# Softmax scale moved into the query norm weight, maxima negated by the reduction itself

## The chip, the core and the metric

One core of a Trainium2 chip runs the whole decoder step. The metric is the device time of one execution in microseconds (us). A core has a TensorE (PE: matmuls, and PEld: its weight loads), VectorE (DVE), ScalarE (ACT), GpSimd (POOL) and SyncE (SP, which here issues most DMAs). Each runs its own instruction stream in order, and they wait for each other on semaphores.

## What is computed

Two layers of a decoder, for one prompt of 512 tokens and for eight short sample sequences of 8 tokens. Layer 0 is a state-space mixer and a feed-forward block, then shared keys and values are made; layer 1 is a differential attention over them and a second feed-forward block. The two attentions, cut to what matters here:

```python
q = rms_norm((h @ w_q).reshape(bsz, L, N_HEADS, 2, HEAD_DK), q_norm)
# prompt, for each block of 128 queries:
s = jnp.einsum('bqhmd,bkhmd->bhmqk', qi, k) * ATTN_SCALE        # ATTN_SCALE = 64 ** -0.5 = 1/8
s = jnp.where(kpos[None, :] <= qpos[:, None], s, -jnp.inf)
p = jax.nn.softmax(s, axis=-1)
w = p[:, :, 0] - lam * p[:, :, 1]
o = jnp.einsum('bhqk,bkhd->bqhd', w, v)
# samples: the same, over 2048 cached keys (16 pages of 128) and the 8 new ones
```

There are 8 heads with two score maps each. `q_norm` is a weight per feature of a head's query, so a factor on it is a factor on every score.

## The kernel before

The step runs as a chain of stages in one program. Dense stages stream weight slabs from memory, split each into two parts of lower precision (ACT and DVE) and multiply on PE. Between the dense stages lie the two attentions.

**Prompt attention.** Eight heads, and in each head four blocks of 128 queries (`i` = 0 to 3) whose rows of scores are 128, 256, 384 and 512 long. For a block, PE computes both score maps into two banks of PSUM (`block_scores`, L837) and signals `s_full`. DVE then does, in `block_max`: add the causal mask `tri` on the diagonal (L2010), take the two row maxima (L2011, a reduction of 128 x 2 x w), and multiply them by minus the scale (L2012), which signals `s_max`. ACT takes the two exponentials with that bias and `scale=SCALE` and sums the rows (`block_exp`, L1402). In `block_weights` DVE inverts the sums (L2019), multiplies one by minus lambda (L2020), scales the second map (L2021) and adds the first (L2022), which signals `w_done`. PE transposes the weights (`block_weights`, L473), DVE copies them out of PSUM (`block_turned`, L2029), and once a head PE multiplies them with the values (`head_values`, L851).

The order is written by hand. On DVE `head_pair` puts `block_max` of the next block ahead of `block_weights` of this one, and `block_turned` of the one before behind it. On PE each block also takes one or two slots of another matrix product (L500), whose slabs SP loads beside the attention. Heads 0 and 1 are unrolled, heads 2 to 5 are two turns of a loop, heads 6 and 7 are unrolled. `step(...)` is an instruction of DVE followed by a wait of DVE for its own completion; instructions without it follow each other with no wait.

**Sample attention.** For each of eight sequences `b`, SP loads 16 pages of keys (`kpg`) and, two sequences later, the 16 pages of its values (`vpg`), 512 KB each, four buffers for either. PE turns a key page (L473), computes scores with it (L904) and multiplies weights with a value page (L948). DVE copies the scores out, 512 at a time, and reduces each copy to a maximum (L2068, L2070). At the end of a sequence come, on DVE, the scores of the 8 new keys (L2076), their maximum (L2077), the maximum of the five partial maxima (L2078), the bias, which is that maximum times minus the scale (L2084, signals `m_ready`), and then in `outputs` the copy of the sequence that is two behind (L2107), for which PE waits before L964 and before the next sequence's transposes. ACT takes the exponential over the whole row in the next sequence (L1442).

**The queries' weight.** `q_norm` lies in column 121 of `vec`. Its one use is `heads(qT, ...)`, where DVE multiplies it and the inverse root into the queries (L2001), after the reciprocal L1996 of the summed squares.

Of the kernel before, what the change touches and what calls it, by code (L numbers as in the profile page):

```python
# [6 lines left out]
ALU = mybir.AluOpType  # L7
ACT = mybir.ActivationFunctionType
# [3 lines left out]
AX_X = mybir.AxisListType.X  # L12
# [53 lines left out]
def yoco_step(nc, a, out):  # L66
    SEQ, D = a["x_prompt"].shape[1:]
    DB, DS = a["x_sample"].shape[:2]
    G, N, PP = a["ssm_b_re"].shape[1:]
    H, DK = a["cache_k"].shape[2], a["cache_k"].shape[4]  # L70
# [12 lines left out]
    assert NCH * CH == T and CH * PP == P  # L83
    C9 = 1 + DB
    SCALE = DK ** -0.5
    LAM_INIT = 0.8 - 0.6 * math.exp(-0.3 * 1)
    QB = SEQ // P
    LAG = 2
    NBUF = LAG + 1
# [60 lines left out]
    vec = keep("vec", [P, 3 * P])  # L150
# [95 lines left out]
    e01 = share("e01", [P, 2, 2, SEQ], 131 * KB)  # L246
    wtT = share("wtT", [P, QB, SEQ], 139 * KB)
    l01 = share("l01", [P, 2, 8], 46 * KB)
# [15 lines left out]
    mq = share("mq", [P, 2, 8], 149 * KB)  # L264
# [6 lines left out]
    ps = nc.alloc_psum_tensor("ps", [P, 8, BANK], F32)  # L271

    with ExitStack() as ctx:
# [6 lines left out]
        def pair(name):  # L280
# [34 lines left out]
        head_in, s_full, s_max, e_done, w_done, wp_turned, wp_copied, pv_full, head_out = sems(  # L315
            "head_in s_full s_max e_done w_done wp_turned wp_copied pv_full head_out")
# [5 lines left out]
        m_ready, e_full, w_ready, w_turned, wt_copied, o_copied, o_turned, o_ready = sems(  # L322
            "m_ready e_full w_ready w_turned wt_copied o_copied o_turned o_ready")
# [729 lines left out]
        def _(act):  # L1053
            A = nc.scalar.activation
            step = Steps(act, act_step)
# [54 lines left out]
            for s in range(CH):  # L1110
                done = A(xch[0:NCH, :, s, :], xcm[0:NCH, s, :].rearrange("c (g q) -> c g q", q=PP), ACT.Copy, scale=ssq[0:NCH, 0, s:s + 1])
# [146 lines left out]
            for r in range(2):  # L1258
                A(hout[0:J, 3 * r, :], ps[0:J, r, 0:P], ACT.Copy)
                done = A(hout[:, 3 * r + 1:3 * r + 3, :].rearrange("p k m -> p (k m)"), ps[:, r, P:3 * P], ACT.Copy)  # L1260
# [117 lines left out]
            for n in range(2 * (QB + 1)):  # L1378
                s, v, i = n % 2, n // (QB + 1), n % (QB + 1)
# [17 lines left out]
            def block_exp(h, i):  # L1397
                w, par = (i + 1) * P, i % 2
                act.wait_ge(s_max, h * QB + (i + 1))
                act.wait_ge(wp_turned, h * QB + (i + 1))  # L1400
                for m in range(2):
                    done = A(e01[:, par, m, 0:w], ps[:, 2 * par + m, 0:w], ACT.Exp, bias=l01[:, par, 2 + m:3 + m], scale=SCALE,  # L1402
                             accum_out=l01[:, par, 4 + m:5 + m])
                done.then_inc(e_done, 1)

# [32 lines left out]
            def weights(b, par):  # L1438

                act.wait_ge(m_ready, b)  # L1440
                q = sc[:, (par - 1) % NBUF]
                A(q, q, ACT.Exp, bias=mq[:, 1, 0:1], scale=SCALE, accum_out=mq[:, 1, 1:2]).then_inc(e_full, 1)  # L1442

            def sequence(b, par, keys=True, soft=True):
                for u in range(PAGES):
# [230 lines left out]
        def _(dve):  # L1676
            TT, TS, STT = nc.vector.tensor_tensor, nc.vector.tensor_scalar, nc.vector.scalar_tensor_tensor
            CP, RED, REC = nc.vector.tensor_copy, nc.vector.tensor_reduce, nc.vector.reciprocal
            step = Steps(dve, dve_step)
# [313 lines left out]
            def heads(src, rows, g, m0):  # L1993

                dve.wait_ge(sums_root, m0 + 1)
                REC(rstd[0:rows, :], rstd[0:rows, :]).then_inc(sums_inv, 1)  # L1996
                for n in range(H):
                    dve.wait_ge(spread, m0 * H + n + 1)
                    b = 4 - 4 * (n % 2) if m0 == 0 else 2 + 4 * (n % 2)
                    t = halves(src[:, n, :])  # L2000
                    STT(t, t, g, ps[:, b:b + 2, 0:HALF], ALU.mult, ALU.mult).then_inc(head_ready, 1)  # L2001

            heads(qT, 2 * H, vec[:, 121:122], 0)

            def block_max(h, i):

                w, par = (i + 1) * P, i % 2
                bank = ps[:, 2 * par:2 * par + 2]
                dve.wait_ge(s_full, h * QB + (i + 1))
                step(TT(bank[:, :, i * P:w], bank[:, :, i * P:w], tri[:, :].unsqueeze(1).to_broadcast([P, 2, P]), ALU.add))  # L2010
                step(RED(l01[:, par, 0:2], bank[:, :, 0:w], AX_X, ALU.max))  # L2011
                TS(l01[:, par, 2:4], l01[:, par, 0:2], -SCALE, None, ALU.mult).then_inc(s_max, 1)  # L2012

            def block_weights(h, i):

# [29 lines left out]
            dve.wait_ge(head_in, 1)  # L2045
            block_max(0, 0)
            head_pair(0, first=True)
            with step.loop(1, H // 2 - 2, 2 * QB * 5) as k:
                head_pair(k)
            head_pair(H // 2 - 1, final=True)  # L2050
            block_turned(H - 1, QB - 1)
# [20 lines left out]
            def new_scores(b, par):  # L2072

                dst = sc[:, par % NBUF, PAGES * P:]
                dve.wait_ge(new_scored, b + 1)
                step(CP(dst, ps[:, 3, 0:CH]))  # L2076
                step(RED(mq[:, 0, 4:5], dst, AX_X, ALU.max))  # L2077
                step(RED(mq[:, 0, 5:6], mq[:, 0, 0:5], AX_X, ALU.max))  # L2078

            def bias(b):  # L2080

                if not isinstance(b, int) or b > 0:
                    dve.wait_ge(e_full, b)
                TS(mq[:, 1, 0:1], mq[:, 0, 5:6], -SCALE, None, ALU.mult).then_inc(m_ready, 1)  # L2084

            def normalize(b, par):

# [39 lines left out]

            sequence(0, 0, vals=False, soft=False)
            sequence(1, 1, vals=False)
            with step.loop(0, (DB - LAG) // NBUF, 5 * NBUF) as i:  # L2130
                for v in range(NBUF):
                    sequence(i * NBUF + (LAG + v), LAG + v)
            sequence(DB, DB, keys=False)
# [38 lines left out]
```

## Time and profile before

| | us |
|---|---|
| median of 3 runs | 2030.5 (2029.11 to 2032.01) |
| the profiled execution, its own time | 2025.17 |
| its span, first to last instruction | 2023.6 |

| engine | busy us | share of the span | instructions |
|---|---|---|---|
| PE | 1853.6 | 92% | 17058 |
| PEld | 1634.1 | 81% | 17058 |
| DVE | 868.1 | 43% | 1472 |
| ACT | 663.2 | 33% | 1090 |
| POOL | 246.0 | 12% | 361 |

The shares are means over stages that have different limits, so a stage has to be read by itself. The granted TensorE clock is 1.0 at 2.4 GHz and 0.5 at 1.2 GHz. A row of the timeline gives the start, the length, the engine, the line, the operation, its output and input with shapes, the number of instructions merged in the row, and in brackets the idle time ahead of it with the work that ended it. A row of the chain of waits gives start, length and what it is; there a piece that another piece follows early is cut at that point.

### The profile page before, as it was taken

Reading aid. Unit: us, or ns where it says so; the run is one execution under the profiler, and the core shown is the slowest. Engines: PE = TensorE matmul, PEld = TensorE weight load, DVE = VectorE, ACT = ScalarE, POOL = GpSimd, SP = SyncE. Lnnn points to the kernel's source line nnn. Section 1 sums busy time; section 2 is a strip of 40 time slices with the busy share of each in tenths; the row PEclk is TensorE's granted clock in tenths of the full one; section 3 lists DMA queues with packets and bytes.
Section 4 is the critical chain, followed back from the end, with each engine's and each line's share of the span. In section 5 each row is a group of like instructions: output and inputs, shape, how many; then the busy total and the mean of one; then the engine's idle time right before and its main releaser. Section 6 shows DMA issues by size and latency. Waiting matters only on the chain.

```text
span 2023.6 us, 43430 instructions
## 1 busy us (share of the span) xinstructions
PE 1853.6 (92%) x17058; PEld 1634.1 (81%) x17058; DVE 868.1 (43%) x1472; ACT 663.2 (33%) x1090; POOL 246.0 (12%) x361
## 2 busy tenths in 40 slices
PE   3997999999999999999787988888769999999998
PEld 1655899999999999996334777667539999999997
DVE  2994245444444333364675222222225544444332
ACT  5341333222222223333334644344122222222212
POOL 3100032000000221393111000000004200000000
PEclk9797999999999999998678999899868999999999
DMA  9776322222222232214343999899851222222222
GB/s 235 247 260 218 101 83 73 84 83 78 78 75 73 83 91 84 83 42 151 111 156 104 308 376 370 330 366 384 322 188 52 75 82 83 83 80 60 82 82 75
DMA packets 245687, 302.95 MB, mean 150 GB/s; under 512 B 10451, under 2 KB 195774, under 8 KB 245438
## 3 DMA queue, kind: packets, MB, share of 16 engines
q1 hardware_dynamic: 241504, 292.14, 43.8%
q10 hardware_dynamic: 3142, 8.11, 1.2%
q8 instruction: 87, 1.43, 0.3%
q0 software_dynamic: 928, 1.06, 0.2%
q14 instruction: 26, 0.21, 0.0%
HBM read 293.89 MB, written 7.37 MB: 149 GB/s over the span
## 4 chain that ended last, share of the span: by engine, by line
PE 35%; SPq 6%; DMA 5%; issue 4%; DVE 2%; ACT 1%; POOL 0%; ACTq 0%; DVEq 0%; POOLq 0%
PE ps L555 23%; PE ps L473 4%; DMA kpg<-in_cache_k 3%; SPq L424 3%; SPq L431 3%; PE ps L799 2%; DMA vpg<-in_cache_v 1%; PE ps L948 1%; PE ps L837 1%; PE ps L788 1%; PE ps L500 1%; PE ps L904 1%; PE ps L851 1%; DVE l L2011 0%; DMA out<-tok 0%
## 5 line engine op out<-in xcount | busy, mean ns | idle before, releaser
L555 PE MATMUL ps<-hr,ws 128*128 128x288 f32 (+1 forms) x5760 | 787.0, 299 | 4.5 <-DVE hr L1900 4.5
L555 PEld LDWEIGHTS ps<-hr,ws 128*128 128x128 f32 x5760 | 782.9, 190 | 7.1 <-DVE hr L1900 5.2
L1882 DVE TENSOR_TENSOR ws<-raw,ws 128x1024 fp32r<-128x1024 f32 x200 | 238.1, 1191 | 534.9 <-ACT ws L1242 534.1
L1242 ACT ACTIVATE ws<-raw 128x1024 fp32r<-128x1024 f32 x200 | 201.5, 1009 | 620.1 <-PE ps L555 559.2
L555 PE MATMUL ps<-gr,ws 128*128 128x288 f32 x2112 | 281.9, 296 | 0.0
L555 PEld LDWEIGHTS ps<-gr,ws 128*128 128x128 f32 x2112 | 281.7, 189 | 0.0
L1436 ACT ACTIVATE kTs<-ps 128x512 f32<-128x512 f32 x256 | 140.0, 596 | 178.4 <-PE ps L473 178.1
L473 PE MATMUL ps<-identz,kpg 128*128 128x128 f32 x1024 | 146.4, 290 | 32.1 <-DMA kpg<-in_cache_k 29.9
L473 PEld LDWEIGHTS ps<-identz,kpg 128*128 128x128 f32 x1024 | 118.5, 148 | 56.8 <-ACT kTs L1436 31.8
L500 PE MATMUL ps<-raw,cond 128*32 128x256 f32 x896 | 88.2, 486 | 32.0 <-DMA raw<-in_w_ada_mix 23.7
L948 PE MATMUL ps<-vpg,wT 128*16 128x128 f32 x2048 | 89.5, 299 | 16.8 <-DMA vpg<-in_cache_v 14.8
L555 PE MATMUL ps<-hg,ws 128*128 128x288 f32 x768 | 101.6, 295 | 3.1 <-DVE mark L1875 3.1
L555 PEld LDWEIGHTS ps<-hg,ws 128*128 128x128 f32 x768 | 101.4, 190 | 3.3 <-issue 3.3
L948 PEld LDWEIGHTS ps<-vpg,wT 128*16 128x16 f32 x2048 | 49.5, 102 | 44.2 <-issue 20.7
L904 PE MATMUL ps<-kTs,qn 128*32 128x128 f32 x2048 | 81.6, 275 | 1.4 <-POOL kn L1649 0.6
L500 PEld LDWEIGHTS ps<-raw,cond 128*32 128x32 f32 x896 | 22.1, 124 | 72.6 <-DMA raw<-in_w_ada_mix 37.6
L1514 POOL TENSOR_TENSOR identz<-x,gain 128x64 f32 (+1 forms) x32 | 10.5, 329 | 576.6 <-DVE x L1972 504.3
L2102 DVE COPY wT<-ps 128x512 f32<-128x512 f32 x32 | 22.1, 692 | 133.1 <-PE ps L473 132.8
L1317 ACT ACTIVATE t<-t,shifts 128x512 f32<-128x512 f32 x44 | 31.8, 724 | 122.7 <-DVE t L1947 122.7
L904 PEld LDWEIGHTS ps<-kTs,qn 128*32 128x32 f32 x2048 | 56.9, 110 | 7.7 <-issue 5.0
L1402 ACT ACTIVATE e<-ps,l 128x128 f32<-128x128 f32 (+3 forms) x64 | 33.2, 524 | 60.9 <-DVE l L2012 60.9
L1954 DVE TENSOR_TENSOR gr<-t,gr 128x576 f32 (+1 forms) x44 | 33.4, 759 | 43.4 <-ACT gr L1320 43.4
(339 smaller groups left out, 1726.7 us busy)
## 6 DMA issues: line engine op xcount, KB each, us to landing
kpg<-in_cache_k SPq DMA_DIRECT2D x128, 512.0 KB, 5.8
vpg<-in_cache_v SPq DMA_DIRECT2D x128, 512.0 KB, 5.9
raw<-in_ffn_w SPq DMA_DIRECT2D x88, 512.0 KB, 3.9
raw<-in_w_ada_mix SPq DMA_DIRECT2D x48, 512.0 KB, 5.4
raw<-in_w_ada_ffn SPq DMA_DIRECT2D x48, 512.0 KB, 4.4
raw<-in_ffn_w SPq DMA_DIRECT2D x48, 384.0 KB, 3.4
raw<-in_w_ada_kv SPq DMA_DIRECT2D x16, 512.0 KB, 5.4
raw<-in_ssm_w_glu SPq DMA_DIRECT2D x16, 512.0 KB, 3.9
```

Source lines behind the costliest of these rows:

```text
L424: page = sp.value_load(pages[0:1, ds(at, 1)], min_val=0, max_val=NPOOL - 1)
L431: sp.dma_start(dst[:, slot].rearrange("p h m -> p (h m)"), a[cache][ds(page, 1)].rearrange(form)).then_inc(ready[slot], 16)
L473: return nc.tensor.transpose(dst, src, ident[0:rows, 0:rows])
L500: last = mm(ps[32 * g:32 * g + 32, b, 0:2 * P], cond[:, k, :], rawk[:, slot, g * 2 * P:(g + 1) * 2 * P], start=(k == 0), stop=(k == KD - 1))
L555: last = mm(ps[:, 4 * s + 2 * tile + h, 0:wide], ws[:, wslot, w, k, :], src[:, k0 + k, v, h * HALF:h * HALF + wide], start=start, stop=(en ...
L799: last = mm(ps[:, b + h, 0:HALF], back[:, n, :], rstd[0:rows, h * HALF:(h + 1) * HALF], start=True, stop=True)
L904: last = mm(ps[32 * g:32 * g + 32, 4 + u // 4 % 2, (u % 4) * P:(u % 4 + 1) * P], qn[:, par % NBUF, h, :], kTs[:, u % 2, h // 4, (h % 4) * ...
L948: last = mm(ps[32 * g:32 * g + HQ, 6, (h // 4) * DV:(h // 4 + 1) * DV], wT[:, u // 4 % 2, (u % 4) * P + h * HQ:(u % 4) * P + (h + 1) * HQ] ...
L1242: A(ws[:, w, 0, 0:nk, :].rearrange("p k n -> p (k n)"), raw[:, slot, 0:nk, :].rearrange("p k n -> p (k n)"), ACT.Copy).then_inc(slab_high, 1)
L1436: A(kTs[:, u % 2, half], ps[:, ((par * PAGES + u) * 2 + half) % 3, :], ACT.Copy).then_inc(kt_ready, 1)
L1882: TT(f(ws[:, w, 1, 0:nk, :]), f(raw[:, slot, 0:nk, :]), f(ws[:, w, 0, 0:nk, :]).bitcast(F32), ALU.subtract).then_inc(raw_done[slot], 1)
L1954: TT(part(gr, k, 1), t2[:, s, :], part(gr, k, 0).bitcast(F32), ALU.subtract).then_inc(g_ready, 1)
```

## The change

`SCALE` (1/8, whose mantissa is that of a power of two) goes from the two exponentials and from the two biases into column 121 of `vec`, with one new instruction of DVE ahead of `heads(qT, ...)`. The scores are then scaled already. The reduction to maxima in `block_max` writes the negated maxima into the place of the bias, and the multiplication behind it is gone. In the sample attention the reduction over five partial maxima moves from `new_scores` to `bias`, behind its wait for `e_full`, writes negated, and takes the place of the multiplication there.

```diff
@@ block_exp, weights (ACT)
-                    done = A(e01[:, par, m, 0:w], ps[:, 2 * par + m, 0:w], ACT.Exp, bias=l01[:, par, 2 + m:3 + m], scale=SCALE,
+                    done = A(e01[:, par, m, 0:w], ps[:, 2 * par + m, 0:w], ACT.Exp, bias=l01[:, par, 2 + m:3 + m],
                              accum_out=l01[:, par, 4 + m:5 + m])
-                A(q, q, ACT.Exp, bias=mq[:, 1, 0:1], scale=SCALE, accum_out=mq[:, 1, 1:2]).then_inc(e_full, 1)
+                A(q, q, ACT.Exp, bias=mq[:, 1, 0:1], accum_out=mq[:, 1, 1:2]).then_inc(e_full, 1)
@@ ahead of heads(qT) (DVE)
+            step(TS(vec[:, 121:122], vec[:, 121:122], SCALE, None, ALU.mult))
             heads(qT, 2 * H, vec[:, 121:122], 0)
@@ block_max (DVE)
-                step(RED(l01[:, par, 0:2], bank[:, :, 0:w], AX_X, ALU.max))
-                TS(l01[:, par, 2:4], l01[:, par, 0:2], -SCALE, None, ALU.mult).then_inc(s_max, 1)
+                RED(l01[:, par, 2:4], bank[:, :, 0:w], AX_X, ALU.max, negate=True).then_inc(s_max, 1)
@@ new_scores, bias (DVE)
                 step(RED(mq[:, 0, 4:5], dst, AX_X, ALU.max))
-                step(RED(mq[:, 0, 5:6], mq[:, 0, 0:5], AX_X, ALU.max))
 
             def bias(b):
 
                 if not isinstance(b, int) or b > 0:
                     dve.wait_ge(e_full, b)
-                TS(mq[:, 1, 0:1], mq[:, 0, 5:6], -SCALE, None, ALU.mult).then_inc(m_ready, 1)
+                RED(mq[:, 1, 0:1], mq[:, 0, 0:5], AX_X, ALU.max, negate=True).then_inc(m_ready, 1)
```

DVE's stream in the unrolled prompt attention, from one block's mask to the copy of another's weights, before (`l_109` holds maxima, biases and sums, `e_107` the exponentials; the number behind L is the line):

```order
L2010 TENSOR_TENSOR ps<-ps,tri 128x2x128 [waits s_full]
L2011 TENSOR_REDUCE l_109<-ps 128x2 [waits dve_step]
L2012 TENSOR_SCALAR l_109<-l_109 128x2 [waits dve_step]
L2019 RECIPROCAL l_109<-l_109 128x2 [waits e_done]
L2020 TENSOR_TENSOR l_109<-l_109,scalars 128x1 [waits dve_step]
L2021 TENSOR_SCALAR e_107<-e_107,l_109 128x256 [waits dve_step]
L2022 SCALAR_TENSOR_TENSOR e_107<-e_107,l_109 128x256 [waits dve_step]
L2029 COPY wtT<-ps 128x128 [waits pv_full,wp_turned]
```

and the same place after the change:

```order
L2012 TENSOR_TENSOR ps<-ps,tri 128x2x128 [waits s_full]
L2013 TENSOR_REDUCE l_109<-ps 128x2 [waits dve_step]
L2020 RECIPROCAL l_109<-l_109 128x2 [waits e_done]
L2021 TENSOR_TENSOR l_109<-l_109,scalars 128x1 [waits dve_step]
L2022 TENSOR_SCALAR e_107<-e_107,l_109 128x256 [waits dve_step]
L2023 SCALAR_TENSOR_TENSOR e_107<-e_107,l_109 128x256 [waits dve_step]
L2030 COPY wtT<-ps 128x128 [waits pv_full,wp_turned]
```

The multiplication and the wait of DVE for the reduction ahead of it are gone, and the reciprocal follows the reduction with only a wait for ACT's exponentials of the block before.

DVE's stream at the end of a sequence in the sample attention's loop, before (`REGISTER_ALU` rows work out the number that a wait compares with):

```order
L2077 TENSOR_REDUCE mq<-sc 128x1 [waits dve_step]
L34 REGISTER_ALU
L2078 TENSOR_REDUCE mq<-mq 128x1 [waits dve_step]
L34 REGISTER_ALU
L2084 TENSOR_SCALAR mq<-mq 128x1 [waits e_full,dve_step]
L2106 REGISTER_ALU
L2107 COPY osb<-ps 128x256 [waits vn_used]
```

and after the change:

```order
L2078 TENSOR_REDUCE mq<-sc 128x1 [waits dve_step]
L34 REGISTER_ALU
L2084 TENSOR_REDUCE mq<-mq 128x1 [waits e_full,dve_step]
L2106 REGISTER_ALU
L2107 COPY osb<-ps 128x256 [waits vn_used]
```

One of four instructions ahead of the copy for PE is gone; the reduction over five values stands where the multiplication stood, with the multiplication's two waits. The streams of the other engines hold the same instructions in the same order.

## Rows read from the trace of the kernel before

**Rows 1.** Busy time by stage: prompt attention, sample attention, the rest behind.

```profile
975.50:1101.50 126.00, 100.54 (x545) 47.94 (x545) 95.26 (x256) 42.52 (x144) 11.86 (x21) 0.76 0.36 117
1101.50:1495.00 393.50, 328.93 (x5608) 258.40 (x5608) 92.81 (x184) 157.53 (x275) 18.21 (x60) 0.91 0.93 344
1495.00:2023.60 528.60, 511.52 (x3660) 497.07 (x3660) 215.12 (x352) 142.63 (x191) 39.00 (x47) 0.97 0.25 74
```

**Rows 2.** The chain of waits in the prompt attention: first, one head's, last L2012.

```profile
977.39 0.18 DVE l L2012
...
1046.51 0.06 DVE l L2012
...
1051.06 1.12 PE ps L473 x4
...
1064.53 0.05 DVE l L2012
```

**Rows 3.** Who waited for whom: engine, line, releaser: us in total, times, longest.

```profile
DVE ps L2010 <- PE ps L837: 13.7, 15, 3.9
DVE rstd L1996 <- ACT rstd L1371: 16.8, 2, 10.1
```

**Rows 4.** Timeline of DVE around L2012 in the loop, and in head 1.

```profile
1045.25 1.23 DVE L2011 TENSOR_REDUCE l<-ps 128x2 f32<-128x1024 f32 x1
1046.51 0.17 DVE L2012 TENSOR_SCALAR l<-l 128x2 f32<-128x2 f32 x1
1046.61 0.17 DVE L2019 RECIPROCAL l<-l 128x2 f32<-128x2 f32 x1
...
1000.95 0.17 DVE L2012 TENSOR_SCALAR l<-l 128x2 f32<-128x2 f32 x1
1001.02 0.16 DVE L2019 RECIPROCAL l<-l 128x2 f32<-128x2 f32 x1
```

**Rows 5.** Timeline of DVE: a reduction with no wait for it behind it.

```profile
1435.27 0.69 DVE L2070 TENSOR_REDUCE mq<-sc 128x1 f32<-128x512 f32 x1
1435.87 0.17 DVE L2076 COPY sc<-ps 128x8 f32<-128x8 f32 x1
```

**Rows 6.** Timeline of heads 6 and 7: the first and the last L2012 there, and the values of head 6's values.

```profile
1077.69 0.17 DVE L2012 TENSOR_SCALAR l<-l 128x2 f32<-128x2 f32 x1
...
1085.90 0.19 PEld L851 LDWEIGHTS ps<-wtT,vh 128*128 128x128 f32 x1 [0.41 <-DVE wtT L2029]
...
1091.16 0.17 DVE L2012 TENSOR_SCALAR l<-l 128x2 f32<-128x2 f32 x1
```

**Rows 7.** Timeline at the end of a sequence, and DVE's L2084 at the next one's.

```profile
1248.87 0.16 DVE L2078 TENSOR_REDUCE mq<-mq 128x1 f32<-128x5 f32 x1
1249.06 0.15 DVE L2084 TENSOR_SCALAR mq<-mq 128x1 f32<-128x1 f32 x1
1249.13 0.41 DVE L2107 COPY osb<-ps 128x256 f32<-128x256 f32 x1
...
1249.60 0.63 PE L964 MATMUL ps<-pick,osb 128*128 128x32 f32 x4 [0.71 <-DVE osb L2107]
...
1294.66 0.15 DVE L2084 TENSOR_SCALAR mq<-mq 128x1 f32<-128x1 f32 x1 [0.36 <-DVE mq L2078]
```

**Rows 8.** Busy time by stretch, within 10 us behind an end of sequence.

```profile
1207.00:1208.00 1.00, 1.00 (x6) 1.00 (x5) 0.00 (x0) 0.82 (x2) 0.00 (x0) 0.50 0.28 111
1255.00:1256.00 1.00, 1.00 (x13) 0.86 (x8) 0.00 (x0) 1.00 (x1) 0.00 (x0) 1.00 0.67 234
```

**Rows 9.** Two stretches of 10.2 us of the prompt attention, and L851 in either clock.

```profile
1032.00:1042.20 10.20, 9.17 (x39) 4.46 (x38) 8.30 (x24) 3.18 (x13) 0.00 (x0) 0.50 0.15 40
...
1083.10:1093.30 10.20, 7.77 (x55) 3.42 (x54) 8.66 (x25) 4.58 (x14) 0.00 (x0) 1.00 0.06 26
...
1085.90 2.42 PE L851 MATMUL ps<-wtT,vh 128*128 128x512 f32 x8
...
1096.56 4.24 PE L851 MATMUL ps<-wtT,vh 128*128 128x512 f32 x8
```

More of the change, by code:

```diff
@@ L85, in yoco_step @@
     SCALE = DK ** -0.5
+    assert math.frexp(SCALE)[0] == 0.5
     LAM_INIT = 0.8 - 0.6 * math.exp(-0.3 * 1)
@@ L2047, in _ @@
             head_pair(0, first=True)
-            with step.loop(1, H // 2 - 2, 2 * QB * 5) as k:
+            with step.loop(1, H // 2 - 2, 2 * QB * 4) as k:
                 head_pair(k)
@@ L2129, in _ @@
             sequence(1, 1, vals=False)
-            with step.loop(0, (DB - LAG) // NBUF, 5 * NBUF) as i:
+            with step.loop(0, (DB - LAG) // NBUF, 4 * NBUF) as i:
                 for v in range(NBUF):
```

## Prediction

> **What bounds the kernel now.** I read first the busy time by stage. The prompt attention takes 126.0 us, with DVE busy for 95.26 us of it and PE for 100.54 us: neither engine is full, so the two wait for each other in turn. The sample attention takes 393.5 us with the DMA engines at 0.93 of their time, so it goes by the pages, and the rest of 528.6 us has PE at 511.52 us and holds no touched line [rows 1]. Nothing ahead of the prompt attention is touched but one instruction.
>
> Then the chain of waits inside the prompt attention, to see which of the 32 uses of L2012 stand on it. In each head the chain runs through DVE for the longest block and often for the short block behind it (mask, maxima, bias, reciprocal, weights), then through PE (transposes, slots of the other product, scores, values of the head before), then back to DVE. The first L2012 on it is at 977.39 and the last that the chain shows at 1064.53, 11 in all [rows 2]. Behind that the chain shows one long stretch without a cause (POOL, which waits for the last head), so for heads 6 and 7 I went by the timeline: DVE never stops from the first L2012 there, at 1077.69, until PE's values of head 6 at 1085.90, whose weight load had itself waited 0.41 us for DVE's L2029. Three uses of L2012 lie in that stretch, and the one at 1091.16 stands ahead of the last weights [rows 6]. That makes 4 more, 15 of 32. The other 17 are over before DVE waits for PE anyway: DVE's mask waited for PE's scores 15 times, 13.7 us together [rows 3].
>
> **The change part by part.** *The bias in the prompt attention.* Before, a reduction that starts at 1045.25 and takes 1.23 us ends at 1046.48; the multiplication starts 0.03 us later (the wait for its own engine), and the reciprocal 0.10 us after that, with no wait between. So the reciprocal starts 0.13 us behind the reduction's end in the loop, and in unrolled code 0.03 + 0.07 = 0.10 us [rows 4]. After the change it follows the reduction with no wait for it. The nearest row is another reduction, L2070: 0.69 us long from 1435.27, and the next instruction starts at 1435.87, 0.09 us ahead of its end [rows 5]. I take 0.08 us. Each use saves 0.13 + 0.08 = 0.21 us in the loop and 0.10 + 0.08 = 0.18 us outside. Of the 15, seven are in the loop and eight outside: 7 x 0.21 + 8 x 0.18 = 2.9 us. The bounds: none of the overlap (15 x about 0.11 = 1.7 us), or also all 32 uses if DVE turned out to be last everywhere (32 x 0.2 = 6.4 us). I stay with 15 because the waits of 13.7 us show where DVE is early.
>
> Here a page of the Trainium skill speaks for less. "VectorE: DVE Perf Modes", section on the DRAIN you can't avoid, says that the next operation of that engine does not start before the pipeline of the one ahead is empty, with or without semaphores. By it the reciprocal would start at the reduction's end, and the 15 uses would save some 1.7 us, not 2.9. The rows of L2070 show a start ahead of the end, so I follow them, and keep the lower figure for the range.
>
> *Negation.* No row shows a negated reduction. I price it at nothing: the reductions' time grows with what they read, and the sign can fall on two results. It could be cheaper than a plain one by nothing that I can name; dearer by at most one more small operation as L2012, 0.17 us [rows 4], which at all 15 places would be 2.6 us and would eat nearly the whole saving.
>
> *The exponentials* lose a constant factor in a field of the instruction. They cost the same. They start about 0.2 us earlier; PE's scores seldom wait for them, so I count this only where the chain's first L2012 releases one.
>
> *The new multiplication* on column 121 is one small operation of 0.17 us as L2012, plus its wait. DVE then waits for ACT's root ahead of L1996: 16.8 us in two places, the longest 10.1, so each is over 6 us [rows 3]. It is hidden, and would cost 0.2 us if not.
>
> *The sample attention.* At the end of a sequence PE waits for DVE's copy (0.71 us), and DVE is in a row of small steps: the maximum of five at 1248.87, the bias at 1249.06, the copy at 1249.13 [rows 7]. After the change the copy follows the last reduction with no wait for it, so it starts that reduction's length less the overlap behind its start: 0.16 - 0.08 = 0.08 us, instead of 0.26 us. That saves 0.18 us at each of the six ends of a sequence that have both keys and an output; one of them has an extra 0.36 us of stall ahead of the bias [rows 7], which I leave where it is. Is this on the path, in a stage that goes by DMA? PE's halt there keeps key and value buffers occupied, and some us later the DMA engines are not full: 0.28 and 0.67 of their time [rows 8]. What PE resumes earlier should fill that hole earlier. 6 x 0.18 = 1.1 us; the bounds are 0 (the queue makes up for it) and 1.1 + 0.36. The reduction now stands behind the wait for `e_full`, but so did the multiplication in its place, and the copy was queued behind that wait before too; no one waits longer.
>
> *The sum.* 2.9 + 1.1 - 0 = 4.0 us. All of it lies ahead of the last dense stages, which start later or earlier by as much. The profiled execution would go from 2025.17 to 2021.2 us. The median of the runs shown lies 5.3 us above that execution; I subtract the same from it: 2030.5 - 4.0 = 2026.5 us. A measurement of this kernel can tell about 0.2%, 4.1 us, from no change, so the forecast sits on that edge.
>
> **What the clock can add or take.** In the prompt attention the granted clock is 0.76 on the mean [rows 1]: it falls to 0.50 after PE has waited for DVE, and comes back after PE has been busy. One stretch of 10.2 us has 0.50 throughout, another of the same length 1.00 throughout, and the same eight matmuls of L851 take 4.24 us in the one clock and 2.42 us in the other [rows 9]. Any shift of when PE pauses can move these stretches.
>
> **Rivals.**
> 1. *The small sum.* The reduction is drained before the reciprocal starts, or negation costs some, or the DMA queue swallows what the sample attention saves: between 0.3 and 2.9 us, say 2.0, 2028.5 us. For it: no row shows this very pair, and the DMA share is 0.93. Against: L2070. The page named above holds the first of these.
> 2. *Faster by the clock.* PE's pauses in each head are 0.2 to 0.4 us shorter; if four stretches of low clock fall away or get shorter, each by about what L851 shows, 4.24 - 2.42 = 1.8 us, that is 7.2 us more: 2019.3 us. For it: shorter pauses. Against: a pause shrinks by a tenth only.
> 3. *Slower by the clock.* The mechanism is the other way round, in the same place: DVE's part is shorter than before, PE's part is what it was, and PE enters its long part (scores, other product, values) with the clock at 0.50 for longer, as from 1032.0 to 1042.2 [rows 9]. Each such lengthening costs up to 1.8 us. From three on they turn the saving round, and five give 9.0 - 4.0 = +5.0: 2035.5 us. For it: heads differ now with nothing else different. Against: nothing makes PE's pauses longer.
> 4. *No effect at all*: the multiplication is gone from the stream, as the order shows, but PE is what ends every head, and DVE's time returns as a longer wait for scores: 2030.3 us. Against: DVE runs without a pause ahead of the weights that PE waits for in heads 6 and 7.
>
> **How the numbers follow.** The forecast case, a sum of 3 to 5.5 us: 0.52. Rival 1: 0.15. Rival 2: 0.12. Rival 3: 0.13. Rival 4: 0.08. Faster by over 0.2%, under 2026.4 us: a little over half of the forecast case (0.30) and rival 2 (0.12), 0.42. Slower, over 2034.6 us: two thirds of rival 3, 0.09. Within: the rest, 0.49. The range from 2021.5 to 2031.5 us takes in the forecast case with the clock's smaller moves, rivals 1 and 4, and leaves out most of rivals 2 and 3.
>
> **What would show it.** Right, step by step: no row of the old L2012; the reciprocal starts about 0.08 us ahead of the reduction's end; the negated reduction over 1024 elements still takes 1.22 to 1.23 us; the prompt attention is 2.5 to 3.5 us shorter than 126.0; DVE's total wait for scores changes little or grows by up to 17 x 0.2 = 3.4 us; the copy at a sequence's end starts about 0.08 us behind the start of the last reduction, and the sample attention is about 1 us shorter than 393.5. Wrong: a longer reduction; a mean clock in the prompt attention that differs from 0.76 by over 0.03 (then rival 2 or 3); a sample attention of the old length (rival 1).

## The result: 2019.4 us, and the profile after

| | before | after |
|---|---|---|
| median, us | 2030.2 (2027.4 to 2032.01, 6 runs) | 2019.4 (2017.45 to 2027.62, 6 runs) |
| the profiled execution, its own time | 2025.17 | 2017.47 |
| its span | 2023.6 | 2015.9 |
| mean granted clock | 0.941 | 0.945 |

The ratio is 0.9957, with a 95% interval of 0.9943 to 0.997: faster by over 0.2%. It stands for 8.7 us; the two medians are 10.8 us apart. The forecast was 2026.5 us with a range of 2021.5 to 2031.5, so the result lies outside it, and the saving is over twice the 4.0 us foreseen. The runs after are also more spread than those before, over 10 us instead of 5, which later runs bear out.

Busy time by stage after, which answers to [rows 1]. The first row begins with DVE's first mask, the second ends with the last inverse root behind the attention:

```profile
core 0: us, PE busy (x) PEld busy (x) DVE busy (x) ACT busy (x) POOL busy (x), PEclk, DMA share, GB/s
975.70:1094.20 118.50, 96.10 (x541) 45.84 (x538) 89.84 (x224) 42.56 (x144) 10.89 (x19) 0.78 0.39 125
1094.20:1498.40 404.20, 335.94 (x5640) 257.55 (x5640) 92.71 (x176) 163.60 (x284) 18.21 (x60) 0.92 0.91 337
```

[Rows 1] were cut at round numbers. Cut like these, before has 976.5 us ahead, 125.0 in the prompt attention, 404.8 in the sample attention and 517.3 behind. After it is 975.7, 118.5, 404.2 and 517.5. Of the 7.7 us between the two spans, 6.5 come from the prompt attention, 0.6 from the sample attention and 0.8 from the stage ahead, which holds nothing but the new multiplication. DVE's busy time in the prompt attention fell by 5.4 us, which is 32 instructions of 0.17 us. PE's fell too, by 3.5 us, for the same matmuls: they ran at a higher clock.

The maxima after, in the timeline of DVE in the loop (answers to [rows 4]):

```profile
1041.78 1.23 DVE L2013 TENSOR_REDUCE l<-ps 128x2 f32<-128x1024 f32 x1
...
1042.92 0.15 DVE L2020 RECIPROCAL l<-l 128x2 f32<-128x2 f32 x1
```

The reciprocal starts 1.14 us behind the start of a reduction of 1.23 us, so 0.09 us ahead of its end. Before, it started 1.36 us behind it. And all the negated reductions, by their line:

```profile
L2013 DVE TENSOR_REDUCE l<-ps x32: 424/824/1226, 976.2 to 1082.8; 128x2 f32<-128x256 f32 x8, 128x2 f32<-128x512 f32 x8, 128x2 f32<-128x768 f32 x8, 128x2 f32<-128x1024 f32 x8
```

L2011 before has the same minimum, median and maximum in ns. The waits, which answer to [rows 3]:

```profile
DVE ps L2012 <- PE ps L838: 13.7, 14, 3.9
```

DVE waits for scores as long as before. The end of a sequence, in the timeline (answers to [rows 7]):

```profile
1239.84 0.16 DVE L2078 TENSOR_REDUCE mq<-sc 128x1 f32<-128x8 f32 x1
1240.03 0.16 DVE L2084 TENSOR_REDUCE mq<-mq 128x1 f32<-128x5 f32 x1
1240.11 0.41 DVE L2107 COPY osb<-ps 128x256 f32<-128x256 f32 x1
...
1240.57 0.63 PE L965 MATMUL ps<-pick,osb 128*128 128x32 f32 x4 [0.52 <-DVE osb L2107]
```

The copy starts 0.08 us behind the start of the last reduction, and PE's pause is 0.52 us where it was 0.71.

### The profile page after: what moved, and what is told of

Its sections match the earlier page's. It is cut to its first block, busy times and chain, and to the rows that moved or that the text cites. A ratio compares the mean times of both kernels' runs of the same rounds, so it can differ in the third digit from the quotient of the medians.

```text
span 2015.9 us, 43370 instructions
## 1 busy us (share of the span) xinstructions
PE 1846.8 (92%) x17058; PEld 1630.4 (81%) x17058; DVE 861.8 (43%) x1433; ACT 662.6 (33%) x1090; POOL 245.3 (12%) x361
## 4 chain that ended last, share of the span: by engine, by line
PE 35%; SPq 6%; DMA 6%; issue 5%; DVE 2%; ACT 1%; POOL 0%; DVEq 0%; ACTq 0%; POOLq 0%
PE ps L556 24%; DMA kpg<-in_cache_k 4%; PE ps L474 4%; SPq L425 3%; SPq L432 3%; PE ps L800 2%; DMA vpg<-in_cache_v 1%; PE ps L838 1%; PE ps L949 1%; PE ps L789 1%; PE ps L501 1%; PE ps L852 1%; PE ps L905 1%; DMA out<-tok 1%; PE ps L965 0%
## 5 line engine op out<-in xcount | busy, mean ns | idle before, releaser
L2069 DVE COPY sc<-ps 128x512 f32<-128x512 f32 x32 | 22.1, 692 | 67.7 <-PE ps L905 67.7
```

## The experiments

The theory that I began with was that of the forecast: the saving is so many uses on the path by 0.2 us, and the rest of the result is the clock's. The rival was that uses off the path were worth something too. "Before" below means the runs of the kernel before on the same chip. All ratios have their 95% interval.

### One part alone, and the same kernel again

The prompt attention's part alone, and the sample attention's part alone. Where a part is undone, the old pair of instructions stands, with -1.0 for `-SCALE`, since the scale is in the weight:

```diff
@@ e1_prompt_only, a3_prompt_only: new_scores, bias as before
+                step(RED(mq[:, 0, 5:6], mq[:, 0, 0:5], AX_X, ALU.max))
-                RED(mq[:, 1, 0:1], mq[:, 0, 0:5], AX_X, ALU.max, negate=True).then_inc(m_ready, 1)
+                TS(mq[:, 1, 0:1], mq[:, 0, 5:6], -1.0, None, ALU.mult).then_inc(m_ready, 1)
@@ e2_sample_only, a4_sample_only: block_max as before
-                RED(l01[:, par, 2:4], bank[:, :, 0:w], AX_X, ALU.max, negate=True).then_inc(s_max, 1)
+                step(RED(l01[:, par, 0:2], bank[:, :, 0:w], AX_X, ALU.max))
+                TS(l01[:, par, 2:4], l01[:, par, 0:2], -1.0, None, ALU.mult).then_inc(s_max, 1)
```

> The scale in the queries' weight and the negated reduction in the prompt attention alone; the sample attention keeps its two small steps, with -1 as the factor. Theory A (15 of the 32 multiplications lay on the path, each worth 0.2 us): about 2.9 us under the kernel before, prompt attention 123 us. Theory B (all 32 count, because PE's work for a block hangs on DVE in every block): 32 x 0.2 = 6.4 us under before, prompt attention 119.5 us, and DVE's waits for PE stay near 23 us in all. Theory C (the extra gain of the changed kernel came from the granted clock, 0.78 instead of 0.76): a gain of 3 us plus what the clock gives, so it follows the mean clock of the prompt attention, and differs from run to run.

> The negated reduction in the sample attention alone; the prompt attention keeps reduction and multiplication, with -1 as the factor. The forecast's term: 6 x 0.18 = 1.1 us under before, sample attention about 1 us shorter. Rival: the DMA queue makes up for it, 0 to 0.3 us. In the changed kernel's own profile this stage was 0.5 us shorter.

Both parts undone, so that only the scale is moved and the new multiplication stays:

> The scale in the queries' weight alone: one multiplication more ahead of the heads, both attentions keep reduction and multiplication with -1. All theories: no difference, ratio 1.000 within its interval, since that multiplication is behind a wait of over 6 us and the exponentials cost the same with a factor of 1; a ratio under 0.999 would mean that part of the gain comes from here.

The first figures were so small beside the whole that the whole and either part were run again, on other chips:

> The changed kernel again, unaltered. It had 0.9957 (0.9943 to 0.997), 8.7 us, while its prompt part alone had 0.9988 and its sample part alone 0.9995, 3.5 us together. If the parts add up, this run gives 0.998 to 0.9985 and the first figure was partly the luck of six runs; if the change as a whole does more than its parts, it gives 0.996 again. Prompt attention in the profile: 118.5 us was the first time, and 121.1 us for the same code in the kernel with the prompt part alone.

> The changed kernel a third time, now beside its two parts. So far 0.9957 and 0.9966 for the whole, 0.9988 and 0.9995 for the parts. Additive with noise: about 0.997. Its prompt attention in a profile was 118.5 us once (mean clock 0.78) and 125.3 us once (0.72); if the clock's pattern is what spreads the runs, this profile is near one of these two.

> The prompt part alone again. If the parts add up and the first figure was low by chance: 0.9975 to 0.998 (4 to 5 us). If the whole has something that neither part has: 0.9988 again, and the whole at 0.996.

> The sample part alone again. Over the profiles so far the sample attention took 409.4 us on the mean of nine kernels with the old code and 405.6 us on the mean of five with the new, while the total of this kernel was 0.9995. If the stage really is 3 us shorter: 0.9985 now. If that was the spread of the stage (403 to 413 us): 0.9995 or 1.000 again.

| kernel | median us (runs) | median before | ratio |
|---|---|---|---|
| the change | 2019.4 (6) | 2030.2 | 0.9957 (0.9943 to 0.997) |
| a1, the change again | 2023.06 (12) | 2030.37 | 0.9966 (0.9948 to 0.9983) |
| a2, the change again | 2023.47 (12) | 2031.19 | 0.997 (0.9953 to 0.9988) |
| e1, prompt part | 2026.6 (12) | 2029.12 | 0.9988 (0.9974 to 1.0001) |
| a3, prompt part again | 2024.22 (12) | 2031.19 | 0.9972 (0.9959 to 0.9986) |
| e2, sample part | 2028.55 (11) | 2029.12 | 0.9995 (0.9982 to 1.0007) |
| a4, sample part again | 2026.47 (12) | 2031.19 | 0.9973 (0.9961 to 0.9985) |
| e5, scale only | 2028.35 (12) | 2029.56 | 0.9993 (0.9981 to 1.0005) |

The ratios of the change itself are savings of 8.7, 6.9 and 6.1 us (the ratio's distance from 1, by 2030). The two parts come to 2.4 and 5.7 for the prompt attention, 1.0 and 5.5 for the sample attention: on the mean 4.1 and 3.2, 7.3 together, which agrees with the whole. The two figures of each part differ by about as much as their intervals allow, so a part's own share is known only to some 3 us. The runs of the change spread more than those of the kernel before: over all of them, each batch about its own mean, the standard deviation is 5.0 us in 30 runs against 2.9 us in 127. The scale and its multiplication cost nothing that can be told.

**Identical code has different lengths.** The stage of the prompt attention, cut as above, in every profile where that stage's code is the same:

| code of the prompt attention | length us | its mean clock |
|---|---|---|
| old (before, e5, e2, a4) | 125.0, 124.1, 124.0, 125.3 | 0.76, 0.78, 0.78, 0.76 |
| new (change, a1, a2, e1, a3, e14) | 118.5, 125.3, 120.6, 121.1, 117.3, 126.1 | 0.78, 0.72, 0.78, 0.76, 0.80, 0.72 |

(e14 is a kernel of a later section; it differs from the change in the sample attention alone.) The old code stays within 1.3 us. The new code ranges over 8.8 us, and within it the length goes with the clock. At the same mean clock of 0.78 the new code is still 3.4 to 5.6 us shorter than the old. The second run of the change itself had the length of before.

By head, from DVE's weights over 512 columns of one head to those of the next, both codes have more than one pattern of lengths. Of the old code, before, e5 and e2 agree within 0.32 us in every head, while a4 differs from e2 by -1.2, +1.0 and +1.9 us in the first three of these stretches, with a stage 1.3 us longer than e2's. Of the new code, the change and a3 are alike (within 0.42 us), so are a2 and e1 (within 0.35), and so are a1 and e14 from the fourth stretch on (within 0.07). One head (its loop's second turn, from one L2023 over 512 columns to the next) in the change's profile:

```profile
1046.33:1059.52 13.19, 10.60 (x70) 4.76 (x66) 11.21 (x28) 5.38 (x19) 1.73 (x3) 0.89 0.62 199
```

the same head in a1, the same kernel:

```profile
1053.13:1068.12 14.99, 12.70 (x68) 5.62 (x66) 11.21 (x29) 5.38 (x19) 1.73 (x3) 0.73 0.55 175
```

and in the kernel before:

```profile
1050.26:1065.55 15.29, 11.71 (x68) 5.17 (x66) 11.97 (x33) 5.38 (x18) 1.73 (x3) 0.82 0.54 172
```

DVE's work is the same 11.21 us in the first two, and no engine waits for a transfer there in either. The clock, 0.89 against 0.73, is the one difference seen, for 1.8 us in one head. In the head ahead of it, DVE waits 2.95 us for PE's values in a1, at the copy L2030, where it waits 2.43 us in the change's profile:

```profile
1047.05 0.29 DVE L2030 COPY wtT<-ps 128x128 f32<-128x128 f32 x1 [2.95 <-PE ps L852]
```

So the question became what the change saves once the clock is taken out of it.

### Which uses count

The negated reduction in the first and last block of each head alone, or in the two middle ones alone:

```diff
@@ block_max; e3_ends: (0, 3), e4_middle: (1, 2); sample attention as before
-                RED(l01[:, par, 2:4], bank[:, :, 0:w], AX_X, ALU.max, negate=True).then_inc(s_max, 1)
+                if i in (0, 3):
+                    RED(l01[:, par, 2:4], bank[:, :, 0:w], AX_X, ALU.max, negate=True).then_inc(s_max, 1)
+                    return
+                step(RED(l01[:, par, 0:2], bank[:, :, 0:w], AX_X, ALU.max))
+                TS(l01[:, par, 2:4], l01[:, par, 0:2], -1.0, None, ALU.mult).then_inc(s_max, 1)
```

> Prompt attention alone, and there the negated reduction only for the blocks of 128 and of 512 keys (i = 0 and 3), where 14 of my 15 uses on the path are; the blocks between keep the multiplication, with -1. Theory A: 14 x 0.2 = 2.8 us under before, nearly all of what the prompt part gives. Theory B: 16 x 0.2 = 3.2 us, half of what the prompt part gives. The two differ in what is left for the next kernel.

> The other half: the negated reduction only for the blocks of 256 and 384 keys (i = 1 and 2). Theory A: one use on the path, 0.2 us under before, and DVE waits some 3 us longer for PE in all. Theory B: 16 x 0.2 = 3.2 us under before, DVE's waits unchanged. Theory C: anything between, going with the mean clock of the prompt attention.

Measured: 0.9986 (0.9974 to 0.9999) for the ends and 1.0012 (0.9999 to 1.0025) for the middle. The order is the forecast's, but each is too small to carry a verdict, and the profiled stages stand the other way round: 125.3 us at a clock of 0.72 for the ends, 123.3 us at 0.78 for the middle. So the next pair made the same cost large. It adds three more small multiplications to each block in the kernel before, 16 blocks by 3 by 0.2 = 9.6 us of DVE's time:

```diff
@@ block_max in the kernel before; e8_dose_middle: (1, 2), e9_dose_ends: (0, 3)
+                for _ in range(3 if i in (1, 2) else 0):
+                    step(TS(l01[:, par, 2:4], l01[:, par, 0:2], -SCALE, None, ALU.mult))
                 TS(l01[:, par, 2:4], l01[:, par, 0:2], -SCALE, None, ALU.mult).then_inc(s_max, 1)
```

> The kernel before, with three more small multiplications and their waits in each block of 256 and 384 keys (i = 1 and 2): 16 x 3 x 0.20 = 9.6 us more work of DVE. Theory A (such work hides behind PE there): under 1 us more, DVE waits for PE some 9 us less in all. Theory B: 9.6 us more. In between: the hiding place, about 19 us of waits behind the first block, is used up in some heads and not in others.

> The kernel before, with three more small multiplications in each block of 128 and of 512 keys (i = 0 and 3), the counterpart of the same dose in the blocks between, which cost 1.0008. The dose is 16 x 3 x 0.20 = 9.6 us of DVE. Theory A (14 of the 16 on the path, at the mixed clock): 8.4 us, 1.004. Theory B (all uses alike): the same small figure as the other dose. Theory C: 8.4 us plus or minus what the clock's pattern does, since PE's pauses get longer: over 10 us if the mean clock falls under 0.72.

In the middle blocks the dose gives 1.0008 (0.9994 to 1.0022), in the end blocks 1.0061 (1.0038 to 1.0085), 12 us. By stage, e8:

```profile
976.70:1102.30 125.60, 99.77 (x541) 47.02 (x539) 102.98 (x304) 42.47 (x144) 11.14 (x20) 0.76 0.37 118
```

and e9:

```profile
975.60:1112.00 136.40, 100.53 (x541) 47.45 (x537) 103.63 (x304) 42.58 (x144) 10.88 (x19) 0.74 0.33 108
```

DVE has some 8 us more of busy time in both, and the stage is 0.6 us longer in one and 11.4 in the other than the 125.0 before. DVE's wait for scores took up some 4 us of the hidden dose; in e8 it is

```profile
DVE ps L2010 <- PE ps L837: 9.7, 10, 3.9
```

where it was 13.7 us [rows 3]. The forecast's split of the uses, longest and shortest block on the path and the middle ones off it, is right in kind for this kernel at this clock. Its size is not: 11.4 us is more than the whole dose of 9.6, so not all of it is DVE's own work; the mean clock was 0.74.

### Holding the clock still

To take the clock out, PE is given something to do while it waits for DVE's weights in the blocks of 384 and 512 keys: 12 transposes of the identity into a bank that is free, whose result nobody reads.

```diff
@@ block_weights (PE): e6_before_fill on the old pairs, e7_after_fill on the change
-                pe.wait_ge(w_done, h * QB + (i + 1))
                 pe.wait_ge(wp_copied, h * QB + (i + 1))
+                if i in (2, 3):
+                    for _ in range(12):
+                        turn(ps[:, 4 + i % 2, 0:P], ident)
+                pe.wait_ge(w_done, h * QB + (i + 1))
```

> The granted clock held up: the multiplication is kept (with -1, the scale in the queries), and PE gets 12 transposes of the identity ahead of the wait for the weights of the blocks of 384 and 512 keys, into a bank that is written over. They add work and change no result. Theory C (heads differ by the clock): the mean clock of the prompt attention goes from 0.76 to over 0.9, and the stage from 125 us to 110 to 118 us. Rival: the pauses are filled, but the added transposes (12 x 0.1 us, sixteen times, 19 us if all of it came on top) outlast the pause, and the stage gets longer.

> The same 12 transposes in the changed kernel. Against the kernel with the transposes and the multiplication: with the clock steady in both, the difference in the prompt attention is the multiplications' own worth. Theory A: 3 us. Theory B: 6.4 us, as DVE is then what ends every block. The sample part adds 0 to 1.1 us in its own stage.

> The kernel before with both the 12 transposes on PE and three more small multiplications in each block of 256 and 384 keys. Without the transposes this dose cost 0.6 us in the stage and 1.0008 in all. If the middle blocks hide behind PE only because PE runs half of its long part at the low clock, then with the clock at 1.0 the dose shows: 6 to 9.6 us over the kernel with the transposes alone, prompt attention 119 to 123 us against 113.2. If they hide at any clock: under 2 us.

Measured: 2018.22 us for e6, 0.9934 (0.9916 to 0.9952); 2010.86 us for e7, 0.9897 (0.9875 to 0.9919). e12, the kernel before with the transposes and the dose of the middle blocks, 2023.28 us, 0.9974 (0.9959 to 0.9989). The stage in e6:

```profile
979.00:1092.20 113.20, 101.11 (x733) 58.43 (x732) 94.80 (x256) 42.87 (x144) 10.91 (x21) 0.97 0.41 131
```

in e7:

```profile
977.70:1085.60 107.90, 100.27 (x733) 58.43 (x732) 89.15 (x224) 42.91 (x144) 10.92 (x21) 0.97 0.43 137
```

and in e12:

```profile
976.50:1097.30 120.80, 104.17 (x733) 59.35 (x732) 102.53 (x304) 42.31 (x144) 11.62 (x20) 0.94 0.38 123
```

How the transposes lie in the pause, in the timeline of PE and DVE of e7:

```profile
1041.73 1.53 PE L474 MATMUL ps<-identz 128*128 128x128 f32 x12
...
1041.95 0.75 DVE L2026 SCALAR_TENSOR_TENSOR e<-e,l 128x512 f32<-128x512 f32 x1
...
1043.09 0.60 PE L474 MATMUL ps<-identz,e 128*128 128x128 f32 x4
```

Three things follow. First, the clock held at 0.97 is worth 11.4 us to the old code (124.6, the mean of four, to 113.2), for 192 more matmuls: more than the whole change.

Second, the change saves 5.3 us in the prompt attention with the transposes (113.2 to 107.9), and 4.6 to 4.7 if the later kernels with the same code there, e13 and e15, are set against e6. The first head of the stage still has a lower clock. Between the 512-column weights of the first and of the last head the clock is 1.00 in both, e6 and e7:

```profile
992.36:1086.75 94.39, 85.23 (x640) 50.49 (x638) 81.91 (x221) 36.74 (x123) 10.35 (x18) 1.00 0.44 140
989.77:1080.14 90.37, 85.28 (x641) 50.67 (x640) 77.07 (x194) 36.77 (x123) 10.39 (x18) 1.00 0.46 146
```

That is 4.0 us for 28 uses, 20 of them by 0.2 us, where the forecast has 13 of these 28 on the path.

Third, the dose of the middle blocks, all but free before, costs 7.6 us of its 9.6 (113.2 to 120.8). Part of that is again the clock, which fell in two heads of e12. The fourth and fifth of the head stretches, in e6:

```profile
1033.28:1047.15 13.87, 12.07 (x91) 6.96 (x90) 11.89 (x33) 5.34 (x18) 1.73 (x3) 1.00 0.35 115
1047.15:1060.62 13.47, 12.61 (x97) 7.61 (x96) 11.89 (x33) 5.38 (x18) 1.73 (x3) 1.00 0.59 195
```

and the same heads in e12:

```profile
1034.34:1050.47 16.13, 13.71 (x91) 7.47 (x90) 12.91 (x38) 5.34 (x18) 1.72 (x3) 0.89 0.29 99
1050.47:1064.52 14.05, 12.66 (x97) 7.61 (x96) 12.81 (x39) 5.26 (x18) 1.99 (x3) 1.00 0.59 187
```

The two heads at 0.89 are 2.1 and 2.3 us longer than in e6, the five at 1.00 only 0.5 to 0.6 us, for a dose of 1.2 us in each. So at a steady full clock about half of the middle work counts, and at the mixed clock next to none did: much of what hid it was PE, which ran part of each head at half clock, so that its scores came late.

### Fewer transposes, the parts again, and the ends of the sequences

Six instead of 12 transposes; the 12 with the prompt part alone; and 8 transposes at the end of each sequence of the sample attention, where PE waits for the copy L2107, alone on the change and together with the 12:

```diff
@@ outputs (PE): e14_fill_ends, e15_fill_all (there with the 12 of block_weights)
+                for _ in range(8):
+                    turn(ps[:, 7, 0:P], ident)
                 pe.wait_ge(o_copied, b - LAG + 2)
```

> The changed kernel with 6 transposes in place of 12. If 6 still hold the clock at 1.0: prompt attention 107 to 108 us as with 12, or a little less. If the pause left is long enough for the clock to fall in some heads: mean clock 0.8 to 0.95, stage 110 to 118 us.

> The 12 transposes and the prompt part, with the sample attention as before: at a steady clock it splits the 7.4 us between the two kernels with transposes. If it is the prompt part alone: 0.9900, prompt attention 108 us. If the sample part gives 1 us there: 0.9905. If it gives 3 us: 0.9915.

> The changed kernel with 8 transposes of the identity on PE at the end of each sequence of the sample attention, between the products with the new values and the wait for DVE's copy, into a bank that is written over. Over the profiles PE's pause there went from 0.71 to 0.53 us with the merged reduction, and the granted clock then stayed up in 6 of 42 such ends, in 0 of 66 with the old code. If it is the pause that makes the clock fall: it stays up at most ends, the low-clock time in the 6 us behind the copies goes from 23 us a kernel to under 10, and the stage is 3 to 6 us shorter than 406 us, less 0.5 us an end that the transposes outlast the pause. If not: low clock as before, and the stage up to 3 us longer.

> The changed kernel with both kinds of transposes, 12 in the prompt attention and 8 at the ends. If the two add up: 0.9897 (with the 12 alone) and another 0.001 to 0.002 from the ends, so 0.988 to 0.989. If the ends give nothing: 0.990 to 0.991.

| kernel | median us (runs) | ratio | prompt attention us, clock | sample attention us |
|---|---|---|---|---|
| e10, 6 transposes | 2009.12 (6) | 0.9908 (0.989 to 0.9927) | 110.7, 0.93 | 408.3 |
| e13, 12, prompt part alone | 2012.25 (6) | 0.9906 (0.9882 to 0.9929) | 108.5, 0.96 | 408.1 |
| e14, 8 at the ends alone | 2024.93 (12) | 0.9976 (0.9962 to 0.999) | 126.1, 0.72 | 407.7 |
| e15, 12 and 8 | 2006.6 (6) | 0.989 (0.9872 to 0.9908) | 108.6, 0.96 | 404.4 |

Six do nearly what twelve do: between the heads the clock is 1.00 with six as well, and what they lose lies mostly behind the last weights, 8.1 us at a clock of 0.58 against 5.5 us at 1.00 in e7. e13 and e15 have e7's code in the prompt attention and its length within 0.7 us. e13's ratio against e7's, 0.9906 and 0.9897, leaves 1.8 us to the sample attention's part, inside either interval. The eight at the ends bring nothing that can be told: e14 has the ratio of a2, and e15 lies within e7's interval. e15 has the lowest median of all kernels that were run and beats both the kernel before and the change; e7 is simpler and as good as far as these runs can tell.

The spread of the runs has not gone with the transposes: the six of e7 lie between 2000.76 and 2014.59 us. What has become steady is the stage.

**The ends of the sequences.** In the kernel before, in the 6 us from the start of the copy, the clock was at 0.50 throughout at the first end and fell at the second:

```profile
1203.22:1209.22 6.00, 5.52 (x32) 5.15 (x36) 1.34 (x4) 1.90 (x4) 1.59 (x6) 0.50 0.72 281
1249.13:1255.13 6.00, 5.53 (x57) 5.13 (x58) 1.33 (x4) 2.77 (x5) 1.58 (x6) 0.72 0.98 371
```

In the change's profile it stayed up at both:

```profile
1196.20:1202.20 6.00, 5.51 (x88) 4.85 (x92) 1.35 (x4) 3.86 (x6) 1.48 (x6) 1.00 0.96 362
1240.11:1246.11 6.00, 5.54 (x88) 4.88 (x92) 1.33 (x4) 3.88 (x6) 1.58 (x6) 1.00 1.00 376
```

PE does 88 matmuls there in the time of 32 or 57. The pause behind which the first of these two began was no short one:

```profile
1196.69 0.63 PE L965 MATMUL ps<-pick,osb 128*128 128x32 f32 x4 [0.91 <-DVE osb L2107]
```

In the chain of waits of the change the same 20 transposes take half as long at an end where the clock held as at the one here where it was low:

```profile
1241.21 2.33 PE ps L474 x20
...
1284.38 5.78 issue
...
1336.90 4.32 PE ps L474 x20
```

At an end where the clock fell part of the way, 0.72 in the 6 us, they take 3.68 us. Over all profiles without transposes at the ends, the clock stayed up in none of 66 ends with the old code (11 kernels) and in 6 of 42 with the new (7 kernels). The mean length of the stage is 409.4 us (404.8 to 413.0) with the old code and 406.2 (403.4 to 408.3) with the new, 3.2 ± 2.1 less. The length of PE's pause does not decide. In a1 the clock fell behind the first of these two pauses and stayed up behind the second:

```profile
1252.37 0.63 PE L965 MATMUL ps<-pick,osb 128*128 128x32 f32 x4 [0.53 <-DVE osb L2107]
...
1394.20 0.63 PE L965 MATMUL ps<-pick,osb 128*128 128x32 f32 x4 [0.52 <-DVE osb L2107]
```

Of four ends with 0.91 us (change, a1, e7, e10) it stayed up at one.

With eight transposes the clock stayed up in 3 of 6 ends in e14 and 3 of 6 in e15. In the timeline of e15 they take 1.09 us, longer than the pause of 0.52 us that they fill, and the merged row of 16 transposes behind them takes 3.33 us:

```profile
1230.73 1.09 PE L474 MATMUL ps<-identz 128*128 128x128 f32 x8
1231.66 0.53 PE L970 MATMUL ps<-pick,osb 128*128 128x32 f32 x4
...
1232.74 3.33 PE L474 MATMUL ps<-identz,kpg 128*128 128x128 f32 x16
```

## Why the forecast missed

**Right: the saving of one use.** The reciprocal starts 0.09 us ahead of the reduction's end where 0.08 was forecast, and 0.22 us earlier behind its start than in the kernel before. The sentence of the Trainium skill that speaks for less ("VectorE: DVE Perf Modes", section on the DRAIN you can't avoid, in the prediction) is not what the row shows. The same section of the Trainium skill adds "A next op that is not held starts earlier", where held means made to wait until every earlier Vector instruction has finished (section "Two Vector instructions with no wait between them"), and with that the trace agrees, by 0.09 us. **Right: negation at nothing** (the same 424, 824 and 1226 ns), **the multiplication on column 121 hidden** (0.9993, interval over 1), and, at the second end, **the pause at a sequence's end shorter by 0.18 us** (0.71 to 0.52).

**Right, within a limit that was not named: 15 of 32 uses.** The doses of e8 and e9 bear the split out in kind for the clock that the kernel had. The step called the middle uses "over before DVE waits for PE anyway", as if that were a matter of the order of work. It was to a large part a matter of the clock: with it at 1.00, e7 against e6, the saving is that of 20 of 28 uses and not of 13.

**Wrong, and the step that failed: the sum was made with the clock's pattern left as it was.** The term of 2.9 us for the prompt attention measured 6.5 in the pair of profiles. Between the means of four profiles of the old code and six of the new it is 3.1 (124.6 to 121.5), and in single profiles anything from 7.3 us less to 1.5 us more than that mean of the old code. A use that is on the path saves its 0.2 us, and PE's pause gets shorter by it. The new code then runs in several patterns of the clock, and a head in one of them is up to 1.8 us shorter than in another (13.19 against 14.99). That PE's pauses are what the clock answers to is shown by e6; how so small a step tips it is only argued.

This is the mechanism of rival 2, which had a chance of 0.12. Its reason against, "a pause shrinks by a tenth only", did not hold. Its size did not hold either: of its four stretches of 1.8 us the pair of profiles has two in the prompt attention (6.5 - 2.9 = 3.6 us). That its 2019.3 us lies beside the measured 2019.4 is luck, as the two repeats have medians of 2023.06 and 2023.47. The pattern moves both ways: a1 and e14 have 0.72 in place of 0.76, which is where rival 3 saw it go, with the stage 0.7 and 1.5 us longer than the old code's mean. The forecast's own sign of this, a mean clock off by over 0.03, was too coarse: in the change's profile it is 0.78 for 6.5 us less, and e5 and e2 have 0.78 with the old code at 124.1 and 124.0 us.

**The sample attention's 1.1 us is low, if anything.** It measured 3.2 ± 2.1 between the stages' means, which just reaches 1.1, and 1.0 and 5.5 as a part alone. PE's pauses at the six ends add up to 4.6 us before and 3.7 in the change, 0.9 less; the first is longer than it was, 0.91 against 0.58. What was left out is that the clock at times stays up at an end, which is worth 1.4 to 2.0 us each (2.33 against 3.68 and 4.32 for the same 20 transposes). Six such ends in seven kernels make 1.2 to 1.7 us a kernel, an estimate from these rows.

The three figures of the change, 8.7, 6.9 and 6.1 us, put the saving at about 7, give or take 2, and the forecast's 4.0 is short by some 3. How these 3 divide between the two stages, the runs do not settle. The first of the three figures is at the upper end; the medians of a1 and a2 would have been inside the range.

**Left open.** What decides which pattern the clock falls into, in one execution and in the next, was not found; each kernel has one profile, so that the spread of a stage between executions is known only across kernels. Why the stage ahead of the attention takes 975 to 981 us with the same code is open too, and so is the stall of 5 to 6 us at the turn of the sample loop (5.27 before, 5.78 after), which the change did not touch.

## What to carry to other kernels

Where a stage has a mean clock between its two levels, an edit of tenths of a microsecond there can move the clock too: price the edit at the lengths as they are and again with the clock up, keep both ends in the range, and measure the final kernel in several batches before its size is believed. Before shaving the other engine's part of such a stage, fill TensorE's pauses with matmuls that nobody reads and hold the pattern; here that alone was worth 13 us (e6), against 7 for the change, and the length of the stage became steady (107.9, 108.5 and 108.6 us in three profiles of the new code, against 117.3 to 126.1). Which work is hidden has to be asked again after that, since some of what was hidden behind a slow TensorE no longer is.

## What the runs showed of the hardware

- One and the same code of a stage ran at several patterns of the granted clock, in different kernels: the new code took 117.3 to 126.1 us at 0.80 to 0.72 in six profiles, the old 124.0 to 125.3 us at 0.78 to 0.76 in four.
- Twelve transposes of an identity, 1.53 us ahead of each of 16 waits, kept the granted clock of the stage at 0.97 instead of 0.76; six kept it at 0.93. Transposes alone in PE's pauses are enough for that.
- At the ends of sequences in the sample attention the clock fell behind pauses of PE of 0.5 to 1.0 us, and the length of the pause does not tell where: 0.52 us with the clock staying up and 0.53 with the clock falling in one profile (a1), 0.91 us with the clock staying up in another. With eight transposes in the pause it still fell in half of the ends.
- The negated reduction takes the time of the plain one, and a DVE instruction that does not wait for the reduction ahead of it starts 0.09 us before that ends.
